# Native fp32 matmuls for q and k of x, and six of the recurrent block's ten chunks decayed one slab earlier

## The diff under test

The weights of q and k of x (two layers) are no longer split. TensorE multiplies `raw` with `h_plain`, an unsplit fp32 copy of the normed activation that ScalarE writes beside `h_hi`; one matmul stands in place of three. The next weights into those buffers wait for the matmuls that read them, not for the split. In the recurrent block two pairs of gates are opened at slab 3 in place of one each at slabs 2 and 3, the decays of six chunks are made at slab 5 and those of four at slab 6, the squared decay of the last four comes from a second exponential, both roots are taken at slab 7, and the gelus are spread over slabs 8 and 9.

```diff
+LIN_OPEN = {3: (0, 1), 4: (2,), 5: (3,), 6: (4,)}
...
-        stage(qk, a[f"w_q{l}"], SLAB, 1, mods=mods, arg=...)
-        stage(qk, a[f"w_k{l}"], SLAB, 1, mods=mods, arg=...)
+        stage(qk, a[f"w_q{l}"], SLAB, 1, native=rope, mods=mods, arg=...)
+        stage(qk, a[f"w_k{l}"], SLAB, 1, native=rope, mods=mods, arg=...)
...
+        h_plain = view(free0 + 2048, DC, T)
+        l_a2 = e_plain[:, 0, 0:RC, :]
...
             def load(s, b, p):
...
-                    wait_up(sp, lo_ready, 2 * g - 3 + f)
+                    if isinstance(b, int) and b == 0 and s.prev is not None and s.prev.native:
+                        sp.wait_ge(half_done, 2 * (s.g0 + p) - 3 + f)
+                    else:
+                        wait_up(sp, lo_ready, 2 * (s.l0 + j) - 3 + f)
...
             def split_hi(nx, f):
-                if nx is None:
+                if nx is None or nx[0].native:
                     return
...
             def high_parts(n, ks):
...
                     nc.scalar.activation(hi[:, k, :], nsq[:, k, :], ACT.Identity, bias=cols[:, 1, k:k + 1])\
                         .then_inc(hn_hi, 1)
+                    if n["plain"] is not None:
+                        nc.scalar.activation(h_plain[:, k, :], nsq[:, k, :], ACT.Identity, bias=cols[:, 1, k:k + 1])\
+                            .then_inc(hn_plain, 1)
...
-                def decays(ks):
-                    for k in ks:
+                def decays(f):
+                    for k in LRU_PARTS[f]:
+                        if f == 1:
+                            nc.scalar.activation(l_a2[:, k, :], l_r[:, k, :], ACT.Exp, scale=small[:, 1, k:k + 1])
                         nc.scalar.activation(l_r[:, k, :], l_r[:, k, :], ACT.Exp, scale=small[:, 3, k:k + 1])\
                             .then_inc(lru_exp, 1)
...
                         prologue(s, b, p, last, is_first)
-                        if j == 9:
-                            roots(1)
+                        if j == 5:
+                            decays(0)
+                        if j == 7:
+                            for f in range(2):
+                                roots(f)
+                        if j == 8:
                             act.wait_ge(lin_gate, 3)
                             gelu(l_gate[:, 0:6, :], l_gate[:, 0:6, :]).then_inc(lru_gelu, 1)
-                            z = arrived(s, b, p, False)
-                            gelu(l_gate[:, 8:10, :], z).then_inc(lin_gate, 1)
-                            act.wait_ge(lin_gate, 4)
-                            gelu(l_gate[:, 6:8, :], l_gate[:, 6:8, :]).then_inc(lru_gelu, 1)
-                            continue
                         z = arrived(s, b, p, is_first)
                         if what == "x":
                             taps(i, z)
+                        elif j >= 8:
+                            gelu(l_gate[:, 2 * i:2 * i + 2, :], z).then_inc(lin_gate, 1)
                         else:
                             nc.scalar.activation(l_gate[:, 2 * i:2 * i + 2, :], z, ACT.Copy).then_inc(lin_gate, 1)
-                        if 2 <= j <= 6:
-                            open_pair(j - 2)
+                        for q in LIN_OPEN.get(j, ()):
+                            open_pair(q)
                         if j == 6:
-                            decays(range(0, 6))
-                        if j == 7:
-                            decays(range(6, RC))
-                        if j == 8:
-                            roots(0)
+                            decays(1)
...
             def split_lo(nx, f):
-                if nx is None:
+                if nx is None or nx[0].native:
                     return
...
                 dve.wait_ge(lru_exp, at.stop)
-                link(nc.vector.tensor_tensor(l_x[:, at, :], l_r[:, at, :], l_r[:, at, :], ALU.mult))
-                nc.vector.scalar_tensor_tensor(out=l_t[:, at, :], in0=l_x[:, at, :], scalar=1.0, in1=l_t[:, at, :],
+                if f == 0:
+                    link(nc.vector.tensor_tensor(l_a2[:, at, :], l_r[:, at, :], l_r[:, at, :], ALU.mult))
+                nc.vector.scalar_tensor_tensor(out=l_t[:, at, :], in0=l_a2[:, at, :], scalar=1.0, in1=l_t[:, at, :],
                                                op0=ALU.add, op1=ALU.mult).then_inc(lru_sq, 1)
...
-                        if 3 <= j <= 7:
-                            pair_input(j - 3)
+                        for q in LIN_OPEN.get(j - 1, ()):
+                            pair_input(q)
+                        if j == 6:
+                            lru_square(0)
                         if j == 7:
-                            lru_square(0)
+                            lru_square(1)
                         if j == 8:
-                            lru_square(1)
                             lru_scan(0)
...
             def half(s, b, p, f, is_first):
-                pe.wait_ge(lo_ready, 2 * g + f + 1)
+                if s.native:
+                    pe.wait_ge(raw_in[p][f], 16 * (s.g0 // 2) + 16 + 16 * b)
+                    pe.wait_ge(hn_plain, natives[id(s)])
+                    for k in range(DC):
+                        c = HALF * f + P * k
+                        ins = nc.tensor.matmul(pb[p][:, f, 0:T], raw[:, p, c:c + P], h_plain[:, k, :], start=k == 0,
+                                               stop=k == DC - 1)
+                    ins.then_inc(half_done, 1)
+                    return
+                pe.wait_ge(lo_ready, 2 * (s.l0 + 2 * b + p) + f + 1)
...
-                        if s.kind == "lin" and 2 <= 2 * b + p <= 6:
-                            open_pair(2 * b + p - 2)
+                        if s.kind == "lin":
+                            for q in LIN_OPEN.get(2 * b + p, ()):
+                                open_pair(q)
```

More of the change, by code:

```diff
@@ L107 @@
     g0: int = 0
+    l0: int = 0
+    native: bool = False
+    prev: object = None
     m0: int = 0
@@ L140, in layer_a @@
         qk = "qr" if rope else "q"
-        stage(qk, a[f"w_q{l}"], SLAB, 1, mods=mods, arg=dict(dst="q", rope=rope, scale=HD ** -0.5, conv=(l, 0, 2)))
-        stage(qk, a[f"w_k{l}"], SLAB, 1, mods=mods, arg=dict(dst="k" if rope else "kc", rope=rope, scale=1.0, conv=(l, 2, 4)))
+        stage(qk, a[f"w_q{l}"], SLAB, 1, native=rope, mods=mods, arg=dict(dst="q", rope=rope, scale=HD ** -0.5, conv=(l, 0, 2)))
+        stage(qk, a[f"w_k{l}"], SLAB, 1, native=rope, mods=mods, arg=dict(dst="k" if rope else "kc", rope=rope, scale=1.0, conv=(l, 2, 4)))
         stage("v", a[f"w_v{l}"], SLAB, 1, mods=mods, arg=dict(dst="v" if rope else "vc", conv=(l, 4, 6), heads=NA_H))
@@ L193, in hp_place @@
         return None if s.arg["kind"] == "a" else DC * T
-    g = xn = 0
+    g = xn = n_split = n_plain = 0
     n_out, last_entry, n_attn, n_adds, n_fold, in_e, last_x = 0, None, 0, 0, 0, False, {}
@@ L200, in build @@
         if what == "slabs":
-            s.g0, s.m0, s.e0, s.x0 = g, m, of_kind.get(s.kind, 0), xn
+            s.g0, s.l0, s.m0, s.e0, s.x0 = g, n_split, m, of_kind.get(s.kind, 0), xn
+            n_split += 0 if s.native else 2 * s.bodies
             if s.mods == 1:
@@ L221, in build @@
             if before is not None:
-                before.nxt = s
+                before.nxt, s.prev = s, before
             before = s
@@ L252, in build @@
                 n_h += s["dest"] != "y"
+                s["plain"] = DC * n_plain if s["x"] == "x" and s["kind"] == "a" and s["v"] == 0 else None
+                n_plain += s["plain"] is not None
                 s["done_x"] = last_x.get(s["x"], 0)
@@ L401, in build @@
             sem(k) for k in ("sq_ready", "sq_added", "sum_ready", "log_ready", "std_ready"))
-        norm_ready, hn_hi, hn_lo = sem("norm_ready"), sem("hn_hi"), sem("hn_lo")
+        norm_ready, hn_hi, hn_lo, hn_plain = sem("norm_ready"), sem("hn_hi"), sem("hn_lo"), sem("hn_plain")
         cols_ready, hp_hi, hp_lo, fix_mul, fix_add = (sem(k) for k in ("cols_ready", "hp_hi", "hp_lo", "fix_mul", "fix_add"))
@@ L509, in load @@
             def load(s, b, p):
-                g, w = s.g0 + 2 * b + p, s.width[p] // 2
-                j = 2 * b + p
+                w, j = s.width[p] // 2, 2 * b + p
                 for f in range(2):
-                    wait_up(sp, lo_ready, 2 * g - 3 + f)
+                    if isinstance(b, int) and b == 0 and s.prev is not None and s.prev.native:
+                        sp.wait_ge(half_done, 2 * (s.g0 + p) - 3 + f)
+                    else:
+                        wait_up(sp, lo_ready, 2 * (s.l0 + j) - 3 + f)
                     sp.dma_start(raw[:, p, HALF * f:HALF * f + w], s.src[p][j, :, w * f:w * (f + 1)])\
@@ L1091, in split_lo @@
             def split_lo(nx, f):
-                if nx is None:
+                if nx is None or nx[0].native:
                     return
                 s, b, p = nx
-                g, w = s.g0 + 2 * b + p, s.width[p] // 2
+                w = s.width[p] // 2
                 at = slice(HALF * f, HALF * f + w)
```

(25 more changed lines are left out.)

## What the kernel has to compute

```python
# first block, for each of two layers
h = modulate(rmsnorm(x, norm1_g[l]), sh1, sc1)
p = h @ w_in[l]                              # glu, q, k, v, gates
q, k, v = (split_heads(u) for u in jnp.split(p[..., GLU_END:QKV_END], 3, axis=-1))
q = rope_2d(q, pos_row, pos_col)
k = rope_2d(k, pos_row, pos_col)
y_conv = conv_branch(p[..., :GLU_END], ...)  # depthwise convolution of 31 taps
...
# second block, the recurrent sublayer
gate, xb = jnp.split(h @ w_in, 2, axis=-1)   # 10 chunks of 128 channels each
xc = conv_b + sum(xp[:, tap:tap + S] * conv_w[tap] for tap in range(4))
r = jax.nn.sigmoid(xblk @ w_r + b_r)         # one 128x128 block for each chunk
i = jax.nn.sigmoid(xblk @ w_i + b_i)
log_a = -8.0 * r * jax.nn.softplus(-lam)
a = jnp.exp(log_a)
b = jnp.sqrt(-jnp.expm1(2.0 * log_a)) * (i * xc)
hs = scan(a, b)
y = (jax.nn.gelu(gate) * hs) @ w_out
```

## The kernel as it stood

| what | value |
|---|---|
| time, median of 3 runs | 2370.16 us (2370.09 to 2372.32) |
| the profiled execution's own time | 2372.22 us |
| its span | 2370.5 us |
| TensorE matmul busy | 2240.5 us (95%) |
| VectorE busy | 1854.8 us (78%) |
| ScalarE busy | 1321.8 us (56%) |
| chain that ended last | TensorE 69%, VectorE 16%, ScalarE 6%, DMA 5%, issue 4% |
| mean granted TensorE clock | 0.975 |

### Profiler output for the unedited kernel

One profiled execution on the slowest core, in us unless ns is written; L12 is line 12 of the kernel. 1 busy time (PEld: TensorE's weight loads), 2 busy tenths in 40 slices (PEclk: granted clock), 3 DMA queues, 4 the chain that ended last, 5 costly groups with the idle time before them and its releaser, 6 DMA issues.

```text
span 2370.5 us, 49729 instructions
## 1 busy us (share of the span) xinstructions
PE 2240.5 (95%) x18210; PEld 2159.9 (91%) x18210; DVE 1854.8 (78%) x3258; ACT 1321.8 (56%) x2140; POOL 120.4 (5%) x231
## 2 busy tenths in 40 slices
PE   7899999989989999798999999999999999989998
PEld 5798899988889999788999999998999999989998
DVE  4796866689789977987997878867877877878655
ACT  4365655536766555376664644556644644676443
POOL 0100000000000000000001001000001001000000
PEclk8999999999999999999999999998999999999999
DMA  8746676564348775444587687681677687735654
GB/s 344 253 141 207 220 239 212 179 205 141 127 143 272 264 251 196 153 143 134 199 276 268 203 285 266 221 268 45 225 271 266 220 284 265 239 119 162 231 167 129
DMA packets 150408, 499.83 MB, mean 211 GB/s; under 512 B 17392, under 2 KB 21616, under 8 KB 148720
## 3 DMA queue, kind: packets, MB, share of 16 engines
q1 hardware_dynamic: 113360, 374.01, 46.0%
q0 software_dynamic: 32544, 119.55, 16.1%
q10 hardware_dynamic: 4352, 4.20, 0.6%
HBM read 496.65 MB, written 1.05 MB: 210 GB/s over the span
## 4 chain that ended last, share of the span: by engine, by line
PE 69%; DVE 16%; ACT 6%; DMA 5%; issue 4%; ACTq 0%; SPq 0%; DVEq 0%; POOL 0%; POOLq 0%
PE bank_pair L1808 21%; PE bank_pair L1809 20%; PE bank_pair L1810 20%; DVE w_lo L1099 5%; DMA modraw<-in_w_mod 4%; DVE arena L1379 3%; ACT w_hi L588 2%; PE ps_o L1821 1%; DVE h_lo L1260 1%; DVE small L1454 1%; DVE modraw L1127 1%; ACT arena L816 1%; DVE arena L1627 1%; PE ps_o L2179 1%; DMA e_plain<-in_w_mod 0%
## 5 line engine op out<-in xcount | busy, mean ns | idle before, releaser
L1099 DVE TENSOR_TENSOR w_lo<-raw,w_hi 128x1024 fp32r<-128x1024 f32 (+2 forms) x764 | 841.7, 1118 | 219.0 <-ACT w_hi L588 215.6
L588 ACT ACTIVATE w_hi<-raw 128x1024 fp32r<-128x1024 f32 (+2 forms) x764 | 730.9, 970 | 413.2 <-PE bank_pair L1810 300.2
L1808 PE MATMUL bank_pair<-h_hi,w_hi 128*128 128x256 f32 x3056 | 880.3, 288 | 23.8 <-DVE w_lo L1099 16.5
L1809 PE MATMUL bank_pair<-h_lo,w_hi 128*128 128x256 f32 x3056 | 869.2, 284 | 0.0
L1810 PE MATMUL bank_pair<-h_hi,w_lo 128*128 128x256 f32 x3056 | 868.5, 284 | 0.0
L1808 PEld LDWEIGHTS bank_pair<-h_hi,w_hi 128*128 128x128 f32 x3056 | 590.7, 193 | 46.9 <-issue 26.1
L1808 PE MATMUL bank_pair<-e_both,w_hi 128*128 128x256 f32 (+1 forms) x2064 | 595.4, 288 | 28.4 <-DVE e_both L1744 13.1
L1809 PEld LDWEIGHTS bank_pair<-h_lo,w_hi 128*128 128x128 f32 x3056 | 591.2, 193 | 0.3
L1810 PEld LDWEIGHTS bank_pair<-h_hi,w_lo 128*128 128x128 f32 x3056 | 590.9, 193 | 0.0
L1809 PE MATMUL bank_pair<-e_both,w_hi 128*128 128x256 f32 (+1 forms) x2064 | 589.2, 285 | 0.0
L1810 PE MATMUL bank_pair<-e_both,w_lo 128*128 128x256 f32 (+1 forms) x2064 | 589.0, 285 | 0.0
(11 more groups left out here) (257 smaller groups left out, 2090.8 us busy)
## 6 DMA issues: line engine op xcount, KB each, us to landing
modraw<-in_w_mod POOLq DMA_DIRECT2D x224, 512.0 KB, 5.0
raw<-in_w_gu SPq DMA_DIRECT2D x176, 512.0 KB, 4.5
raw<-in_w_up SPq DMA_DIRECT2D x132, 512.0 KB, 5.2
raw<-in_w_gate SPq DMA_DIRECT2D x48, 512.0 KB, 3.7
raw<-in_w_dn SPq DMA_DIRECT2D x64, 384.0 KB, 4.5
raw<-in_w_dn SPq DMA_DIRECT2D x64, 320.0 KB, 3.5
raw<-in_w_down SPq DMA_DIRECT2D x48, 384.0 KB, 5.1
raw<-in_w_down SPq DMA_DIRECT2D x48, 320.0 KB, 3.5
```

What stands on the lines that cost most here:

```text
L588: nc.scalar.activation(w_hi[:, p, HALF * f:HALF * f + w], raw[:, p, HALF * f:HALF * f + w], ACT.Copy)\
L1099: nc.vector.tensor_tensor(w_lo[:, p, at], raw[:, p, HALF * f:HALF * f + w], w_hi[:, p, at].bitcast(F32), ALU.subtract).then_inc(lo_ready, 1)
L1808: nc.tensor.matmul(out, l[0], r[0], start=start, stop=False)
L1809: nc.tensor.matmul(out, l[0], r[1], start=False, stop=False)
```

## Expected

The prediction took VectorE to set the pace where q and k of x are made. From 2370.2 us it took 13.3 for splits, added 2 for copies and took 5 for the recurrent block: 2353.9, predicted as 2354 us, range 2344 to 2365.

## On the chip

About level: a run takes 0.28% less time than it did.

The changed kernel took 2363.51 us (median of 8 runs, 2360.23 to 2366.33), the kernel before 2371.22 us (8 runs, 2362.78 to 2376.78): a ratio of 0.9972, with a 95% interval of 0.9959 to 0.9985. By that ratio it is 6.6 us faster (the two medians lie 7.7 us apart), clear of the noise, and by either figure less than half of the 16.2 us that were forecast.

The account below looks back on a forecast made before the run.

Parts of the forecast that it names:

- The plain copies: Norm ahead of the first glu slab: eight ScalarE copies a layer at 0.40 us, mostly beneath matmuls, cost 2 us in all.
- The splits of q and k: Where q and k of x are made: three split pairs a layer leave VectorE's path, 6 x 2.21 = 13.3 us saved.
- A native slab at 6.9 us: q and k of x: TensorE's 16 matmuls take 6.9 us a slab, just keeping up with VectorE's 6.84 us.
- the rival of 2405 us: Native slabs at half clock: 13.8 us each, 38 us more for eight, ending at 2405 us; chance of slower 0.05.
- The recurrent block: Before the next stage, TensorE idles 13.1 us; earlier decays, roots and gelus shorten the tail, saving 5 us; scans stay behind.

## Looking back

### Why the prediction was right in direction and wrong in size

The forecast was 2354 us, 16.2 us faster; measured were 6.6 us (ratio 0.9972). The gain comes mostly from the splits of q and k that VectorE no longer makes, 10.4 us by the traces. The main cause of its small size is that ScalarE's plain copies of h for the native matmuls stand on the path: the norms in which they are made grew by 6.4 us, of some 13 us that the rest of the change earns. With the copies alone added to the kernel before, it took 2374.79 us (ratio 1.0025, about 6 us slower); with the same copies moved into the third glu slab of each layer, the changed kernel took 2356.18 us (ratio 0.9946). With the recurrent block's part alone it took 2367.03 us, so the native q and k with moved copies are worth 10.9 us in the timed runs as well. All three terms of the forecast missed the same way: the copies by 4.4 us, the splits by 2.9, the recurrent block by 2.4.

- **The plain copies, forecast at 2 us in all, mostly beneath matmuls: the step that failed most.** The price of one was right, 0.40 us, eight a layer. Wrong was that they hide. They stand between the high parts of h, ahead of the next weight splits in ScalarE's in-order program; each group of four puts the next split 1.6 us later, and VectorE's low split and TensorE wait for it. The norm of layer 0 grew by 4.76 us: 3.2 us is the copies, the rest comes with the granted clock, which was 1.00 there before and 0.57 for the 8 us after TensorE had starved. Not all of that fall is surely the copies': with q and k split as before and no copies it fell there as well, for 4 us, and the norm took 25.42 us, 1.48 more than before. Layer 1 grew by 1.59 us. That ScalarE was busy for 14 of those 24 us said nothing of it: what mattered was what stood behind the copies in its program. With the copies moved, layer 0's stretch was 23.94 us again.
- **The splits of q and k, forecast at 13.3 us for three pairs a layer at 2.21 us: right in kind, 10.36 us in size.** Layer 0 gave 6.49 of the 6.63 forecast, partly by luck, as it was not as counted: VectorE's program had three of the eight half splits in glu, so 2.5 pairs were saved behind it, where 49.79 us became 44.08 (from the last product of the modulation to the gate stage), and 0.8 us within. Layer 1 gave 3.87. The forecast had TensorE start ahead of VectorE and just keep up; here it did not start ahead. The last product of the modulation ended at 941.59 us, and VectorE waited 1.53 us for the first native slab and its copy, and later 0.75 us for the split of v's first weights. With the copies moved, the same waits were 1.65 and 0.44 us. The chain of the changed kernel in layer 1 shows what they waited for (start, us, engine, tile, line):

```profile
935.47 17.28 PE bank_pair L1946 x80
952.77 3.79 DMA raw<-in_w_v
956.58 1.07 ACT w_hi L600
```

  TensorE's native slabs run without a break, then the load of v's weights, which may start only when native matmuls have read that buffer, then its split. In layer 0 VectorE was still at the modulation when the first native slab was ready, and didn't wait for it.
- **A native slab at 6.9 us: right.** 17.28 us for 80 records is 0.216 us each, two records a matmul, sixteen matmuls a slab: 6.91 us.
- **The clock at half all through the native slabs (the rival of 2405 us) did not come.** While TensorE made the native slabs (492.30 to 519.90 us, and 935.47 to 963.07 us) the granted clock was 1.00 in both layers.
- **The recurrent block, forecast at 5 of the 13.1 us in which TensorE idles: 2.57 us.** Without the rest of the change the stretch was just as short (66.82 us). The old code took 69.38 us in one trace and 71.08 in another, so 2.6 to 4.3 us by the traces; the timed runs (ratio 0.9992, interval 0.9978 to 1.0005) exclude neither that nor 5. The step that was mis-sized is how far the tail shortens: the squares and roots did move ahead, and TensorE's idle time in the stretch fell from 15.0 to 11.9 us (69.38 - 54.36 and 66.81 - 54.90), but the products and scans behind them, which the forecast had stay, kept their length. Windows of the changed kernel from the first decays to the end of the scans:

```profile
2090.00:2110.00 20.00, 19.65 (x152) 19.03 (x150) 12.36 (x15) 19.84 (x38) 0.00 (x0) 1.00 0.30 97
2110.00:2121.00 11.00, 9.15 (x72) 8.74 (x72) 8.38 (x10) 10.42 (x12) 0.00 (x0) 1.00 0.41 120
2121.00:2131.00 10.00, 0.13 (x1) 0.16 (x1) 9.90 (x20) 2.61 (x7) 0.00 (x0) 0.72 0.21 66
```

  ScalarE is busy 19.84 of 20.00 us and then 10.42 of 11.00: with two more table loads and four more exponentials its program sets when the last splits come. The chain that ended last runs through ScalarE alone from 2089.03 to 2108.99 us; before, it ran through TensorE up to 2106.04 us. What the loads and exponentials cost by themselves no run shows. With the early decays put back one slab, and two loads fewer, the stretch was longer, 72.42 us. The tail behind it, products and scans, is VectorE's and has the same length as before, as its timeline shows, first in the changed kernel, then before:

```profile
2115.79 1.96 DVE L1114 TENSOR_TENSOR w_lo<-raw,w_hi 128x1024 fp32r<-128x1024 f32 x2 [2.55 <-ACT w_hi L600]
2117.66 1.75 DVE L1745 TENSOR_TENSOR e_plain<-e_plain 128x1536 f32<-128x1536 f32 x1
2119.45 3.60 DVE L1747 TENSOR_TENSOR_SCAN arena<-arena,e_plain 128x256 f32<-128x256 f32 x6
...
2127.83 2.44 DVE L1747 TENSOR_TENSOR_SCAN arena<-arena,e_plain 128x256 f32<-128x256 f32 x4
```

```profile
2123.43 1.75 DVE L1728 TENSOR_TENSOR e_plain<-e_plain 128x1536 f32<-128x1536 f32 x1
...
2133.60 2.44 DVE L1730 TENSOR_TENSOR_SCAN arena<-arena,e_plain 128x256 f32<-128x256 f32 x4
```

  From the first product of the roots to the end of the second scans there are 12.6 us (2117.66 to 2130.27), as before (2123.43 to 2136.04); the change only let that tail start 2.6 us earlier in its stretch. TensorE is nearly idle for the last 10 us. The first scan stands in slab 8's place of VectorE's program behind a split that itself waited 2.55 us for ScalarE. Whether an earlier place for the scan would shorten it was not tried.

The Trainium skill, ScalarE: Activation LUTs, section What ACT_TABLE_LOAD costs, puts a load at about 1283 ns and a drain of about 1380 ns on top. The traces agree on the load, 1.28 us; of the drain they show nothing on the path. ScalarE's timeline in the changed kernel:

```profile
2089.03 1.07 ACT L600 ACTIVATE w_hi<-raw 128x1024 fp32r<-128x1024 f32 x1 [0.20 <-PE bank_pair L1831]
2090.11 1.28 ACT L1043 ACT_TABLE_LOAD   x1
2091.41 2.50 ACT L1043 ACTIVATE arena<-arena,small 128x256 f32<-128x256 f32 x6
```

The split ahead of the load ends at 2090.10 us, the load runs from 2090.11 to 2091.39, and the exponentials start at 2091.41. The measurement decides: the two extra loads are 2.6 us of ScalarE here, where an estimate by the page's figures would be 5.3.

### What to carry to other kernels

Work added to an engine that is idle a good part of a stretch isn't free if the engine runs in order and something on the path stands behind it: read what comes next in that engine's program, not its busy share, and put the new work where nothing waits behind it. Here the same sixteen 0.40 us copies cost 6 us in one place and next to nothing 30 us later. When an engine is relieved of work, count the pieces from its program at the place where it is the limit (2.5 pairs here, not 3 or 4), and look at what it will wait for next.

### What the hardware showed that was not expected

- A native fp32 matmul leaves two matmul records: 256 for 128 matmuls, at 0.216 us start to start; a 128x128 block of weights against 256 columns takes 0.43 us, against three fp32r products at 0.12 us, 0.36 us. On TensorE the native form is the dearer one; it earned because it freed VectorE.
- A short starvation can cost more than itself. In layer 0's norm TensorE was busy 7.29 of 11.00 us, and the granted clock was 0.57 over the 8 us that followed. The clock fell there in all three traces with the copies in the norm (0.88, 0.88 and 0.94 over the stretch), and in one of three without them (0.93, against 1.00 and 1.00). In that one TensorE was busy 1.56 of the 4 us ahead of the fall; in the two in which the clock stayed up it was busy 1.54 and 1.56 us at the same place. A single trace therefore doesn't tell what a change did to the clock. Layer 1's norms ran at 0.94 before and 1.00 in the kernel with moved copies.
